# Two decoder layers on eight cores: the results go out through a ring of compact blocks, to one long row per partition and block

### What does this kernel compute?

```python
def _ln(x, g, b):
    xf = x.astype(jnp.float32)
    mu = jnp.mean(xf, -1, keepdims=True)
    var = jnp.mean(jnp.square(xf - mu), -1, keepdims=True)
    y = (xf - mu) * lax.rsqrt(var + LN_EPS) * g.astype(jnp.float32) + b.astype(jnp.float32)
    return y.astype(x.dtype)

def _layer(x, ...):
    ...
    x = _ln(DEEPNORM_ALPHA * x + mix, ln1_g, ln1_b)
    up_ext = jnp.concatenate([ffn_prev, x @ w_up], 1)
    hc = _dwconv3(up_ext, ffn_conv_w)
    g, val = jnp.split(hc, 2, -1)
    f = (jax.nn.silu(g) * val) @ w_down
    x = _ln(DEEPNORM_ALPHA * x + f, ln2_g, ln2_b)
    return x, new
```

### What does the change do?

ScalarE's last step writes its result into `X` instead of `xT`: into one of six slots, each of which holds a block of four chunks without gaps. A block that takes the slot of an earlier one first waits until that one has landed. Each store then moves one contiguous row per partition, into an output of 12 blocks with rows of 4 x 384 numbers. The host puts the blocks together.

```diff
+NOUT = 6
+OUTW = 384
...
+    def out(self, gi, c):
+
+        lo, hi = self.out_columns(gi)
+        at = ((4 * gi + c // 4) % NOUT * 4 * OUTW) + c % 4 * (hi - lo)
+        return self.M.X[:, :, :].rearrange("p c n -> p (c n)").bitcast(F32)[:, at:at + hi - lo]
+
+    def out_block(self, gi, q):
+        lo, hi = self.out_columns(gi)
+        at = (4 * gi + q) % NOUT * 4 * OUTW
+        return self.M.X[:, :, :].rearrange("p c n -> p (c n)").bitcast(F32)[:, at:at + 4 * (hi - lo)]
+
+    def out_columns(self, gi):
+        return max(self.geo.GRP[1][gi][0], self.geo.H), self.geo.GRP[1][gi][1]
...
-            e.activation(out=core.xT(s.j, s.lo, s.hi) if final else core.X(s.j, s.lo, s.hi), in_=core.xT(s.j, s.lo, s.hi),
+            lo, block = s.lo, 4 * s.gi + s.j // 4
+            if final:
+                lo = core.out_columns(s.gi)[0]
+                if block >= NOUT:
+                    w.wait_ge(K.oy[block % NOUT], block - NOUT)
+            e.activation(out=core.out(s.gi, s.j) if final else core.X(s.j, s.lo, s.hi), in_=core.xT(s.j, lo, s.hi),
                          func=AF.Identity, scale=core.ln(l, s.j, s.t), bias=core.ln(l, s.j, s.t + 1)).then_inc(*K.aln.did(("aff", *at)))
...
-            lo = max(s.lo, H0)
+            block, (lo, hi) = 4 * s.gi + q, core.out_columns(s.gi)
             w.wait_ge(K.aln, ("aff", l, s.t, s.gi, 4 * q + 3))
-            e.dma_start(out=d.yT[:, 4 * q:4 * q + 4, lo - H0:s.hi - H0],
-                        in_=M.xT[:, 4 * q:4 * q + 4, lo - BASE:s.hi - BASE]).then_inc(*K.oy.did((s.gi, q)))
-    w.wait_ge(K.oy, (2, 3))
+            e.dma_start(out=d.y[block, :, 0:4 * (hi - lo)], in_=core.out_block(s.gi, q)).then_inc(*K.oy[block % NOUT].did(block))
+    for block in range(12 - NOUT, 12):
+        w.wait_ge(K.oy[block % NOUT], block)
...
-        yT=dout("yT", [128, NCH, max(NMS) + NS]),
+        y=dout("y", [12, 128, 4 * OUTW]),
```

More of the change, by code:

```diff
@@ L108 @@
 ONES = "tile att sums aev aatt aln vev vatt vln gwin gv0 gln".split()
-SIXTEENS = ("ident sk skd prat dtab kcT veff vrow pw cw psc stc stp lnp fcw stf spill oconv opool oy oks offno").split()
-FAMILIES = dict(slab0=NSLOT, slab1=NSLOT, xp=len(XPIECES), xt=NCH, g=2, okp=2, ovp=2, offnt=2)
+SIXTEENS = ("ident sk skd prat dtab kcT veff vrow pw cw psc stc stp lnp fcw stf spill oconv opool oks offno").split()
+FAMILIES = dict(slab0=NSLOT, slab1=NSLOT, xp=len(XPIECES), xt=NCH, g=2, okp=2, ovp=2, offnt=2, oy=NOUT)
 Counts = collections.namedtuple("Counts", ONES + SIXTEENS + list(FAMILIES))
@@ L1540 @@
     "Dram", "xg xr ckT ck cv cvk s_conv s_pool s_ffn s_ffn1 w_in w_o w_up w_dn w_dl conv_w ffn_cw pool_w pool_scale lnp sinks sinkd "
-    "gtab dtab ident prat flag yT kpT vpo kso vso convT poolT ffnT ffno spill")
+    "gtab dtab ident prat flag y kpT vpo kso vso convT poolT ffnT ffno spill")
 def declare(nc):
@@ L1796, in assemble @@
         nm = NMS[half]
-        y = r["yT"].transpose(2, 1, 0).reshape(-1, D)
+        y = []
+        for gi, (lo, hi) in enumerate(GEO[half].GRP[1]):
+            n = hi - max(lo, GEO[half].H)
+            y.append(r["y"][4 * gi:4 * gi + 4, :, 0:4 * n].reshape(4, 128, 4, n).transpose(3, 0, 2, 1).reshape(n, D))
+        y = np.concatenate(y, 0)
         y_prompt[b, half * NMS[0]:half * NMS[0] + nm] = y[:nm]
```

### What does the profiler show before the change?

How to read it: one execution, slowest core, us unless ns; L and a number is a source line. 1 busy time by engine, 2 the same in 40 slices (tenths; PEclk the granted TensorE clock), 3 DMA queues, 4 the chain that set the end, 5 groups by cost and what they waited for, 6 DMA issues and landing times.

```text
span 2813.1 us, 51507 instructions; the slowest of 8 cores (2806.9 to 2813.1 us)
## 1 busy us (share of the span) xinstructions
PE 2719.1 (97%) x18484; PEld 1737.0 (62%) x18484; DVE 1454.5 (52%) x3254; ACT 925.9 (33%) x2005; POOL 515.2 (18%) x779
## 2 busy tenths in 40 slices
PE   6999999999999999999998989999999999999994
PEld 4655666666666666666665556666666666666663
DVE  0375467563555355435615744765535544563456
ACT  1565056330232033113635730643203311330236
POOL 2221063000000000001723101710000000001025
PEclk9999999999999999999999999999999999999997
DMA  9513824434443533344473255334444334434425
GB/s 159 110 31 68 201 45 80 79 77 86 76 76 58 94 70 65 67 87 76 84 199 51 46 144 109 61 76 75 81 89 76 61 68 84 76 66 73 89 47 126
DMA packets 84337, 238.02 MB, mean 85 GB/s; under 512 B 9288, under 2 KB 30032, under 8 KB 83536
## 3 DMA queue, kind: packets, MB, share of 16 engines
q0 software_dynamic: 61136, 190.23, 38.9%
q1 hardware_dynamic: 22944, 44.41, 5.4%
HBM read 405.99 MB, written 21.27 MB: 152 GB/s over the span
## 4 chain that ended last, share of the span: by engine, by line
PE 90%; DVE 2%; issue 2%; ACT 2%; DMA 2%; POOL 1%; DVEq 0%; POOLq 0%; ACTq 0%; SPq 0%
PE ps L740 56%; PE ps L797 22%; PE ps L776 4%; PE ps L785 4%; PE ps L755 1%; DMA X<-xg 1%; PE ps L909 1%; PE ps L834 1%; PE ps L815 1%; PE ps L859 1%; DMA slab<-w_in 0%; DMA vpo<-scr 0%; PE ps L865 0%; DVE xT L1313 0%; ACT xT L1033 0%
## 5 line engine op out<-in xcount | busy, mean ns | idle before, releaser
L740 PE MATMUL ps<-X,slab 128*128 128x386 bf16 (+3 forms) x10944 | 1680.5, 315 | 27.6 <-DMA slab<-w_in 12.6
L740 PEld LDWEIGHTS ps<-X,slab 128*128 128x128 bf16 x10944 | 1058.9, 97 | 631.8 <-issue 55.8
L797 PE MATMUL ps<-H,slab 128*128 128x384 bf16 (+1 forms) x4224 | 647.5, 313 | 0.0
L976 ACT ACTIVATE scr<-ps,fcw_s 128x384 f32<-128x384 f32 (+1 forms) x528 | 291.7, 554 | 1060.7 <-PE ps L740 1058.2
L797 PEld LDWEIGHTS ps<-H,slab 128*128 128x128 bf16 x4224 | 411.1, 97 | 223.6 <-issue 1.1
L1248 DVE SCALAR_TENSOR_TENSOR scr<-ps,fcw_s,scr 128x384 f32<-128x384 f32 (+1 forms) x528 | 308.3, 584 | 357.8 <-ACT scr L976 351.2
L1251 DVE SCALAR_TENSOR_TENSOR scr<-ps,fcw_s,scr 128x384 f32<-128x384 f32 (+1 forms) x528 | 309.0, 585 | 58.4 <-DVE scr L1248 4.6
L1384 POOL DMA_DIRECT2D slab<-w_up x88 | 47.2, 536 | 910.0 <-PE ps L740 678.3
L1258 DVE TENSOR_TENSOR H<-scr 128x384 bf16<-128x384 f32 (+1 forms) x264 | 141.8, 537 | 93.2 <-ACT scr L994 63.5
L1004 ACT ACTIVATE scr<-xT 128x384 bf16<-128x384 f32 (+1 forms) x192 | 94.0, 495 | 209.2 <-DVE xT L1207 82.4
L1430 POOL TENSOR_TENSOR H<-H,xT 128x384 f32<-128x384 f32 (+1 forms) x168 | 146.9, 874 | 40.5 <-DVE xT L1226 11.9
(11 more groups left out here) (183 smaller groups left out, 1573.7 us busy)
## 6 DMA issues: line engine op xcount, KB each, us to landing
slab<-w_up POOLq DMA_DIRECT2D x176, 512.0 KB, 7.0
slab<-w_dn POOLq DMA_DIRECT2D x96, 384.0 KB, 5.8
slab<-w_in POOLq DMA_DIRECT2D x56, 512.0 KB, 11.1
slab<-w_o POOLq DMA_DIRECT2D x32, 512.0 KB, 7.7
xT<-xr SPq DMA_DIRECT2D x16, 531.0 KB, 14.1
xT<-spill SPq DMA_DIRECT2D x16, 531.0 KB, 11.0
slab<-w_dl POOLq DMA_DIRECT2D x16, 512.0 KB, 7.5
spill<-xT SPq DMA_DIRECT2D x2, 3072.0 KB, 19.9
```

Of the source, the lines that this page charges most:

```text
L740: mm = e.matmul(PSB[s.bank][:, 0:n], lhsT=core.weights(s.slab, k, s.mcol * 128, 128), rhs=core.X(k, s.lo, s.hi), start=(k == 0), stop=(k = ...
L797: mm = e.matmul(PSB[s.bank][:, 0:n], lhsT=core.weights(s.slab, i, s.mcol * 128, 128), rhs=core.H(c, s.lo, s.hi), start=(i == 0), stop=(i = ...
L976: e.activation(out=M.scr[s.buf][:, 0:m], in_=PSB[s.bank][:, 0:m], func=AF.Copy, scale=core.fcw(l, PR0[s.b] + s.j + s.t * NPAIR, 0)).then_i ...
```

### How fast was the old version?

| | before |
|---|---|
| time, median of 3 runs | 2815.65 us (2814.37 to 2815.93) |
| profiled execution, its own time | 2814.66 us |
| span of its slowest core (core 0) | 2813.1 us |
| spans of the eight cores | 2806.9 to 2813.1 us |
| PE busy | 2719.1 us, 97% of the span |
| DVE / ACT / POOL busy | 1454.5 / 925.9 / 515.2 us |
| stores of `yT` | 12, the first issued at 2751.1 us, the last at 2796.9 us |

### What was predicted before the run?

The prediction took the final store transfers as the bound. Its sum had one term, the drain at 240 GB/s, saving 4.5 us from about 2815.5 us: 2811 us, range 2806.5 to 2816.3.

### What happened to the run time?

The kernel needs nearly the same time, 0.36% less.

The changed kernel is faster: 2805.66 us (median) against 2815.26 us, a ratio of 0.9964 with a 95% interval of 0.9952 to 0.9976. That is about 10 us, with 7 to 13.5 us inside the interval. Executions in which one die ran at a lower clock are left out of every ratio here, and of the times that the experiments give; each ratio compares with the kernel before, run beside it.

A forecast was written before the change was run, and what follows sets the result against it.

The forecast's parts named there:

- the drain of the last stores: At the kernel's end, after TensorE finishes: transfers set the end; SP waits 12.5 us for the last store, engines idle.
- the drain's term: Last seven stores, 4.77 MB: at 240 GB/s they take 20 us, landing near 2805 instead of 2809.5 us, 4.5 us saved.
- The bound on the gain: Final wait of 12.5 us shrinks to about the 5.1 us of an unqueued block: 7.4 us saved, 2808 us.
- the shared limit counts bytes: Final stores: if the limit shared between cores counts bytes alone, nothing is saved and the time stays near 2815.5 us.
- The strongest way to the other side: Longer rows drain no faster and ScalarE waits some 3 us on the ring: 2818 us; slower given 0.07.

### Why was the prediction wrong?

The main cause of the outcome is how the pieces lie in the output: where they begin and end, and how many there are that begin or end off a multiple of 64 B. In the kernel before, the stores drained at 171 to 184 GB/s on core 0 with full DMA engines, and most of their pieces began and ended off multiples of 64 B (the pitch of 4248 B is 66 times 64 B and 24 B more, so seven starts in eight are off). With the same number of pieces, equally short, but with both ends on multiples of 64 B, the blocks of the last group landed in 3.5 us instead of 13.8 us, the rate was 325 GB/s, and the kernel took 0.9975 of its time (0.9963 to 0.9986). The change has the same effect (3.3 us, 0.9964): its rows begin at multiples of 6144 B, and only the end of a row, one per partition and block, can fall off. The new source has no part in it: with the ring as the source and the output of before the kernel took 1.0004 of its time (0.9994 to 1.0014). The time, 2805.66 us, lies below the forecast range of 2806.5 to 2816.3 us; a gain of over 0.2% had been given a chance of 0.40.

- **Where the kernel is bound.** The prediction named the drain of the last stores, with every engine idle for the 12.5 us that SP waits. That was right: this wait shrank to 3.4 us in all, and ScalarE's work beside it did not change. On the other cores waits of 12.9 to 17.7 us shrank to 2.5 to 3.4 us.
- **The size of the drain's term; this step failed.** The prediction took 240 GB/s as a guess between two rates of the old trace, 171 GB/s with both cores storing and 265 GB/s with one, which gave 4.5 us. Measured were 334 GB/s on core 0 while core 1 stored too, with DMA engines that were no longer full, and a gain of 10 us: the drain kept up with the work, and no queue of stores was left. The error was to take both rates as bounds on what new addresses can reach: they were rates of the old pieces, in a part of the kernel in which many cores stored. The old trace held a higher one: from 2752 to 2754 us core 0 sent one block at 361 GB/s, while cores 1 to 3 moved 62 to 93 GB/s in that stretch of their own spans. At that rate the 4.77 MB of the last seven stores take 13 us and are gone about when the last block is ready, so no queue would have been forecast.
- **The bound on the gain.** It was set at 7.4 us, from the 5.1 us median of the blocks that did not seem to queue. Those blocks were slowed as well: they land in 3.3 us now. So the bound was too tight, and the measured gain exceeds it. The shortest landing of the old trace, 3.8 us, would have given 8.7 us; on core 0 the time from the last store to the end fell by 8.8 us. The two lines of the old trace that the forecast did without are the stretch of core 0 with the 361 GB/s and its landings:

```profile
2752.00:2754.00 2.00, 2.00 (x15) 1.19 (x13) 1.07 (x3) 1.47 (x4) 2.00 (x3) 1.00 1.00 361
```

```profile
DMA to landing us min/median/max: 3.8/9.2/14.1
```

- **What is shared between the cores.** The prediction allowed that the shared limit counts bytes, and then nothing would be saved. It does not: the same bytes left at nearly twice the rate, 585 GB/s on cores 0 and 1 together from 2786 to 2796 us, against 376 GB/s before, each core on the clock of its own span. Before, the two together did hardly more than core 0 alone with the same pieces, 361 GB/s while cores 1 to 3 stored little. So the limit shared before is one that pieces off 64 B bring down.
- **Which property of the rows helps.** The prediction named both the longer rows and the new start addresses, and did not separate them. Either does most of the work: short pieces with both ends on multiples of 64 B landed in 3.5 us and gave the 0.9975 above, and long rows begun off such multiples landed in 4.7 to 8.1 us and took 2803.2 and 2805.8 us, in two executions, as little as the change itself. The number of ends off 64 B would explain both, but not everything: short pieces with starts on multiples of 512 B and the last group's ends off took 0.9972, and the same ends with starts on multiples of 64 B took 1.0005. Why is open.
- **The strongest way to the other side.** ScalarE was to wait about 3 us on the ring. Its waits show none on a transfer, on any core.

The Trainium skill, "DMA: Bandwidth & Descriptors", section Specifications, gives 512 B as the smallest transfer for line rate, and says that below it the engine reads, modifies and writes. Every piece here was 1008 B or longer, and pieces of 1176 to 1536 B fell to 171 GB/s; so by these runs that size is not sufficient, and where such pieces begin and end counts as well. Whether a read and a write back of the partly covered 64 B is the mechanism is not shown here; the runs show only that the cost hangs on where the pieces begin and end, and that it is large when several cores store at once.

The Trainium skill, "HBM Reference", section Specifications (TRN2), says that two cores of a pair, both streaming, get about 358 GB/s each. If cores 0 and 1 are such a pair, which no run here shows, the trace of the changed kernel, with 334 GB/s on core 0 and 251 GB/s on core 1 in the same ten microseconds of their spans, is compatible with it; the 171 to 184 GB/s of before, with pieces off 64 B, lie far below it.

### What carries over to other kernels?

When a kernel ends on its stores, look first at the rate while the DMA engines are full, and at the address of every piece in the output: pitch, offset and width, each as a multiple of 64 B. Padding them is enough, and the packing is then a choice: short pieces, padded so that both ends lie on such multiples, gained 0.25% here (0.14% to 0.37%), an interval that overlaps the 0.36% (0.24% to 0.48%) of long rows. Padding the starts alone is not safe: with the last group's ends still off, it gained 0.28% at one pitch and nothing at another. Do not take the rate of the old pieces, drained while other cores store, as the bound for new ones; the best rate and the shortest landing that a single block shows in the same trace are better bounds.

### What did the runs show of the hardware?

- Stores most of whose pieces begin and end off 64 B drained at 171 to 184 GB/s on core 0, with all DMA engines busy, while the other cores stored too, and at up to 361 GB/s while cores 1 to 3 stored little. With short pieces that begin and end on multiples of 64 B core 0 reached 325 GB/s in the same part of the kernel.
- The number of pieces made no measurable difference to the time once the ends were on such multiples: 6144 short pieces took 0.9975 of the time before, the change's 1536 rows 0.9964, with overlapping intervals.
- Starts on multiples of 64 B with the last group's ends off them were erratic: that group landed in 6.4 us on one core and 21.3 us on another, at rates down to 80 GB/s. With starts on multiples of 512 B the same pieces landed in 5.9 to 7.6 us over the cores. Why these two differ stays open.
- Which cores share the limit stays open too. The old trace points to two: from 2780 to 2786 us core 1 sent 333 GB/s beside 79 GB/s on core 0, while cores 2 and 3 sent 185 and 187 GB/s, each in that stretch of its own span; no run tests it.
